# Retention value and gate products moved between the rotated projections of a hybrid decoder layer, block scores folded into the compressed-values product, token-major values in one product of 256 columns

### Which function is being tuned?

```python
xn = rms_norm(x, ln1_w)
(nq, nkc, nvc, nks, nvs, nkw, nvw, ngate, rq, rk, rv, rg) = split(xn @ w_in)   # 1024 -> 2840
# NSA, 8 query heads of 64 in 2 groups; q, kc, ks, kw are RMS-normed and rotated
k_cmp, v_cmp = compress(kc), compress(vc)       # blocks of 32, stride 16; silu inside
p_cmp = masked_softmax(q @ k_cmp.T / 8)
o_cmp = p_cmp @ v_cmp
p_slc = sum over the group's 4 heads of p_cmp @ overlap     # 32 block scores; the top 8 blocks are selected
o = sigmoid(g0) * o_cmp + sigmoid(g1) * o_sel + sigmoid(g2) * o_win
# retention, 4 heads; rq and rk are rotated without a norm
y = group_norm(retention(rope(rq), rope(rk), rv))
mix = concat(o, silu(rg) * y)
h = x + mix @ w_out
out = h + square(relu(rms_norm(h) @ w_up)) @ w_down         # 1024 -> 4096 -> 1024
```

### What was edited?

- Step `rv` moves into k = 0 to 3, `kvg` to k = 5 to 8, `rg` into k = 7 to 10; `rv` and `rg` now all use PSUM bank 7, which `vc` and `kvg` use too. The transposes of the feed-forward input move to k = 11 and 12. The weight order becomes S0, S4, S1, S2, S3, S5.
- `kvg` computes both groups of values in one product of 256 strided columns.
- The overlap matrix stands beside the compressed values, so one product of 97 columns gives output, block scores and denominator; the bank is released after the scores are read. Two constants are loaded after the initial memsets.

```diff
-            keys += [(n, k) for k in ("S0", "S1", "S2", "S3", "S4", "S5", "CK", "CV")]
+            keys += [(n, k) for k in ("S0", "S4", "S1", "S2", "S3", "S5", "CK", "CV")]
...
                 for k in range(NTASK + 2):
                     yield ("proj", n, k)
                     if k == 4:
                         yield ("vc", n)
-                    if k in (3, 4, 10):
+                    if k in (4, 10):
                         yield ("wfree", (n, KEY[k]))
                     yield ("rope_norm", n, k - 1)
+                    if k < 4:
+                        yield ("rv", n, k)
+                        if k == 3:
+                            yield ("wfree", (n, "S0"))
+                            yield ("wfree", (n, "S4"))
+                    if 5 <= k < 9:
+                        yield ("kvg", n, k - 5)
+                        if k == 8:
+                            yield ("wfree", (n, "S2"))
                     if 7 <= k < 11:
-                        yield ("kvg", n, k - 7)
+                        yield ("rg", n, k - 7)
                         if k == 10:
-                            yield ("wfree", (n, "S2"))
-                    if k >= 11:
-                        yield ("rv", n, 2 * (k - 11))
-                        yield ("rv", n, 2 * (k - 11) + 1)
-                        if k == 12:
-                            yield ("wfree", (n, "S4"))
+                            yield ("wfree", (n, "S5"))
+                    if k >= 11 and n > 0:
+                        yield ("T", n - 1, "h", 2 * (k - 11))
+                        yield ("T", n - 1, "h", 2 * (k - 11) + 1)
                     yield ("rope", n, k - 2)
...
-                for t in range(4):
-                    yield ("rg", n, t)
-                    if n > 0:
-                        yield ("T", n - 1, "h", t)
-                yield ("wfree", (n, "S5"))
...
                     for kc in range(8):
-                        pe.matmul(bank[7][:, 0:128], T8[0][:, kc, ts_], w[:, kc, 128:256],
-                                  start=kc == 0, stop=kc == 7, skip_group_check=True)
-                    for kc in range(8):
-                        pe.matmul(bank[7][:, 128:256], T8[0][:, kc, ts_], w[:, kc, 384:512],
+                        pe.matmul(bank[7][:, 0:256].rearrange("p (v d) -> p v d", v=2), T8[0][:, kc, ts_],
+                                  w[:, kc, :].rearrange("p (v two d) -> p v two d", v=2, two=2)[:, :, 1],
                                   start=kc == 0, stop=kc == 7, skip_group_check=True)
...
-                    b = (7, 0, 2, 1)[t]
+                    b = 7
...
-                    b = ring("A")
+                    b = 7
...
-                    if kind == "c_pv":
-                        b2 = ring("A")
-                        pe.wait_ge(*evac[b2])
-                        psl3 = bank[b2][:, 0:132].rearrange("p (q e) -> p q e", q=4)
-                        for qs in range(4):
-                            mm = pe.matmul(psl3[:, qs, :], pt[:, qs * 128:(qs + 1) * 128], ovl, start=qs == 0,
-                                           stop=qs == 3, skip_group_check=True)
-                        tok["psl", n, g, r] = b2
...
                         dve.tensor_tensor(dst, o3[:, :, 0:64], scale, ALU.mult).then_inc(*up("dve_branch"))
+                        dve.tensor_tensor(sctmp, o3[:, :, 64:96], rdi[x].unsqueeze(2).broadcast_to([128, 4, 32]),
+                                          ALU.mult).then_inc(*up("dve_branch"))
                         evac[b] = at("dve_branch")
-                        dve.tensor_tensor(sctmp, psl3[:, :, 0:32], rdi[x].unsqueeze(2).broadcast_to([128, 4, 32]),
-                                          ALU.mult).then_inc(*up("dve_branch"))
-                        evac[b2] = at("dve_branch")
...
+                    pool.wait_ge(*tok["init"])
                     for g in range(2):
                         pool.dma_start(ksT[64:96, g, :], cd["c_E"]).then_inc(*up("const_sw", 16))
+                        pool.dma_start(vcmp_aug[:, g, 64:97], cd["c_ovl"]).then_inc(*up("const_sw", 16))
```

More of the change, by code:

```diff
@@ L125, in build @@
         trigt = sb("trigt", [128, 128], BF16)
-        ovl = sb("ovl", [128, 33], BF16)
         selbias = sb("selbias", [128, 16, 32], F32)
@@ L154, in build @@
         vcmpT = sb("vcmpT", [64, 2, 128], BF16)
-        vcmp_aug = sb("vcmp_aug", [128, 2, 66], BF16)
+        vcmp_aug = sb("vcmp_aug", [128, 2, 98], BF16)
         state = sb("state", [64, 4, 128], F32)
@@ L649, in pe_program @@
                     b = tok["acc", n, g, r]
-                    o3 = bank[b][:, 0:260].rearrange("p (q e) -> p q e", q=4)
-                    v = {"c_pv": vcmp_aug[:, g, 0:65], "w_pv": vw_aug[:, kt, g, 0:65], "s_pv": vs_aug[:, kt, g, 0:65]}
+                    e = 97 if kind == "c_pv" else 65
+                    o3 = bank[b][:, 0:4 * e].rearrange("p (q e) -> p q e", q=4)
+                    v = {"c_pv": vcmp_aug[:, g, 0:97], "w_pv": vw_aug[:, kt, g, 0:65], "s_pv": vs_aug[:, kt, g, 0:65]}
                     pe.wait_ge(*tok["exp", (n, g, r, kt), kind[0]])
@@ L1057, in dve_program @@
                     b = tok["acc", n, g, r]
-                    o3 = bank[b][:, 0:260].rearrange("p (q e) -> p q e", q=4)
+                    e = 97 if stage == "c" else 65
+                    o3 = bank[b][:, 0:4 * e].rearrange("p (q e) -> p q e", q=4)
                     dst = o_nsa[:, :, r * 64:(r + 1) * 64]
@@ L1065, in dve_program @@
                     dve.wait_ge(*tok["pv", n, g, r])
-                    dve.tensor_scalar(rd[x], o3[:, :, 64], 1e-30, None, ALU.max).then_inc(*up("dve_branch"))
+                    dve.tensor_scalar(rd[x], o3[:, :, e - 1], 1e-30, None, ALU.max).then_inc(*up("dve_branch"))
                     dve.wait_ge(*at("dve_branch"))
@@ L1073, in dve_program @@
                     if stage == "c":
-                        b2 = tok["psl", n, g, r]
-                        psl3 = bank[b2][:, 0:132].rearrange("p (q e) -> p q e", q=4)
                         dve.tensor_tensor(dst, o3[:, :, 0:64], scale, ALU.mult).then_inc(*up("dve_branch"))
+                        dve.tensor_tensor(sctmp, o3[:, :, 64:96], rdi[x].unsqueeze(2).broadcast_to([128, 4, 32]),
+                                          ALU.mult).then_inc(*up("dve_branch"))
                         evac[b] = at("dve_branch")
-                        dve.tensor_tensor(sctmp, psl3[:, :, 0:32], rdi[x].unsqueeze(2).broadcast_to([128, 4, 32]),
-                                          ALU.mult).then_inc(*up("dve_branch"))
-                        evac[b2] = at("dve_branch")
                         dve.wait_ge(*at("dve_branch"))
@@ L1219, in pool_program @@
                     for dst, key in ((rt, "c_rt"), (onesb, "c_ones"), (cmpmask, "c_cmpmask"),
-                                     (trile, "c_trile"), (trigt, "c_trigt"), (ovl, "c_ovl")):
+                                     (trile, "c_trile"), (trigt, "c_trigt")):
                         pool.dma_start(dst, cd[key]).then_inc(*up("const_sw", 16))
+                    pool.wait_ge(*tok["init"])
                     for g in range(2):
                         pool.dma_start(ksT[64:96, g, :], cd["c_E"]).then_inc(*up("const_sw", 16))
+                        pool.dma_start(vcmp_aug[:, g, 64:97], cd["c_ovl"]).then_inc(*up("const_sw", 16))
                     pool.dma_start(pek, pek_d).then_inc(*up("const_sw", 16))
```

### What does the profiler show before the change?

The page is one execution under the profiler, slowest core; times in us unless marked ns, Lnnn a source line. Parts: engine busy times, 40 slices in busy tenths (PEclk is TensorE's granted clock), DMA queues, the critical chain, the costliest instruction groups (busy, mean ns, idle before and its releaser), DMA issues.

```text
span 2262.7 us, 45634 instructions; the slowest of 8 cores (2252.8 to 2262.7 us)
## 1 busy us (share of the span) xinstructions
PE 1936.2 (86%) x14192; PEld 1023.2 (45%) x14192; DVE 1092.0 (48%) x2810; ACT 1190.7 (53%) x2497; POOL 45.4 (2%) x70
## 2 busy tenths in 40 slices
PE   3557879898898987989889988989889898898899
PEld 1334444444444444545444444444444444454444
DVE  6456744447443474333846474444744347433312
ACT  3245556544665445755564455644466554666451
POOL 2100011100000000000000000000000000000000
PEclk9856989999999998999999999999999999999999
DMA  9960399964222541214443344225422254222533
GB/s 183 166 161 2 112 205 187 202 227 168 78 101 76 177 168 66 106 66 151 150 145 131 131 159 159 102 87 177 168 85 94 75 180 147 76 76 76 187 135 127
DMA packets 74851, 298.02 MB, mean 132 GB/s; under 512 B 8896, under 2 KB 29504, under 8 KB 49024
## 3 DMA queue, kind: packets, MB, share of 16 engines
q1 hardware_dynamic: 42912, 240.55, 30.5%
q0 software_dynamic: 31712, 54.56, 12.7%
HBM read 279.39 MB, written 43.52 MB: 143 GB/s over the span
## 4 chain that ended last, share of the span: by engine, by line
PE 65%; DVE 11%; ACT 9%; issue 8%; DMA 5%; DVEq 0%; POOL 0%; ACTq 0%; POOLq 0%; SPq 0%
PE pb L753 19%; PE pb L769 19%; PE pb L636 5%; PE pb L658 4%; PE pb L737 3%; ACT sb_PT L889 2%; DMA sb_WS<-w_in 2%; PE pb L532 2%; PE pb L477 2%; PE pb L544 2%; PE pb L461 2%; ACT sb_relu_t L923 2%; PE pb L622 1%; DVE sb_xh L1163 1%; ACT sb_tokb L800 1%
## 5 line engine op out<-in xcount | busy, mean ns | idle before, releaser
L889 ACT ACTIVATE sb_PT<-pb 128x512 bf16<-128x512 f32 (+3 forms) x1056 | 462.6, 484 | 327.9 <-PE pb L658 199.1
L753 PE MATMUL pb<-sb_T,sb_WS 128*128 128x512 bf16 x2048 | 508.0, 396 | 25.0 <-ACT sb_PT L889 6.8
L769 PE MATMUL pb<-sb_WS,sb_actT 128*128 128x512 bf16 x2048 | 483.0, 383 | 5.1 <-DVE sb_xh L1171 3.8
L1171 DVE TENSOR_TENSOR sb_xh<-sb_xh,pb 128x512 f32<-128x512 f32 x256 | 174.9, 686 | 385.7 <-PE pb L769 384.6
L753 PEld LDWEIGHTS pb<-sb_T,sb_WS 128*128 128x128 bf16 x2048 | 197.4, 101 | 260.2 <-issue 75.8
L769 PEld LDWEIGHTS pb<-sb_WS,sb_actT 128*128 128x128 bf16 x2048 | 195.2, 98 | 223.2 <-issue 16.3
L923 ACT ACTIVATE sb_relu_t<-pb 128x512 f32<-128x512 f32 x256 | 152.7, 597 | 215.0 <-PE pb L753 212.8
L636 PE MATMUL pb<-sb_QT,sb_ksT 96*128 96x512 bf16 (+3 forms) x640 | 216.2, 357 | 3.5 <-ACT sb_QT L897 1.4
L658 PE MATMUL pb<-sb_vs_aug,sb_PT 128*128 128x65 bf16 x2176 | 169.0, 194 | 23.4 <-ACT sb_PT L889 21.7
L658 PEld LDWEIGHTS pb<-sb_vs_aug,sb_PT 128*128 128x128 bf16 x2176 | 132.3, 98 | 120.0 <-issue 46.3
L928 ACT ACTIVATE sb_actT<-sb_relu_t 128x512 bf16<-128x512 f32 x256 | 161.2, 630 | 27.1 <-ACT sb_relu_t L923 0.4
(11 more groups left out here) (172 smaller groups left out, 2384.8 us busy)
## 6 DMA issues: line engine op xcount, KB each, us to landing
sb_WS<-kept SPq DMA_DIRECT2D x175, 1024.0 KB, 5.8
kept<-sb_WS POOLq DMA_DIRECT2D x25, 1024.0 KB, 12.1
sb_xh<-x SPq DMA_DIRECT2D x32, 512.0 KB, 5.1
out<-sb_xh SPq DMA_DIRECT2D x32, 512.0 KB, 3.1
sb_xs<-x SPq DMA_DIRECT2D x28, 512.0 KB, 3.9
sb_WS<-w_up POOLq DMA_DIRECT2D x8, 1024.0 KB, 18.0
sb_WS<-w_down POOLq DMA_DIRECT2D x8, 1024.0 KB, 18.7
sb_WS<-w_in POOLq DMA_DIRECT2D x5, 1024.0 KB, 22.8
```

The costliest lines, as they stand in the source:

```text
L753: mm = pe.matmul(bank[b], w[:, kc, fs * 128:(fs + 1) * 128], T8[1][:, kc, :], start=kc == 0, stop=kc == 7, skip_group_check=True)
L769: mm = pe.matmul(bank[b], actT[fc % 4][:, fs, t * 128:(t + 1) * 128], w[:, fs, nh * 512:(nh + 1) * 512], start=fc % 2 == 0 and fs == 0, st ...
L889: act.activation(PT[slot][:, lo:hi], bank[b][:, lo:hi], AF.Exp, scale=0.125).then_inc(*up("act_exp"))
L1171: dve.tensor_tensor(dst, dst, bank[b], ALU.add).then_inc(*up("dve_res"))
```

### What were the times without the change?

| | |
|---|---|
| time, median of 3 | 2263.14 us (2261.14 to 2400.34) |
| profiled execution | time 2264.75 us, span 2262.7 us on its slowest core |
| PE (TensorE) busy | 1936.2 us, 86% |
| ACT (ScalarE) busy | 1190.7 us, 53% |
| DVE (VectorE) busy | 1092.0 us, 48% |
| chain of work that ended last | PE 65%, DVE 11%, ACT 9%, issue 8%, DMA 5% |
| table loads of ScalarE | 8 each at the Sigmoid of `kvg` (L858), the Silu of `rg` (L870) and the first Exp of attention (L889), and one at the start; 1283 ns each |

### What was expected?

TensorE was taken as the limit, waiting in the projections, with VectorE nearly as full. Seven tiles about 6.5 us later give +45 us, less 10 us for the scores +35 us: 2298 us, range 2245 to 2335.

### What happened to the run time?

New time over old: 1.034, so slower.

The changed kernel takes 2341.56 us against 2265.52 us, medians of 4 runs each; the ratio is 1.034, with a 95% interval of 1.0313 to 1.0368. It is slower by 76 us, and 6.6 us above the top of the stated range. In some executions the cores of one die run at a lower clock and the time is several per cent longer; the ratios leave these out, so where a median and a ratio differ, the ratio counts.

What follows compares the result with a forecast made beforehand.

Steps and rivals of the forecast that it cites:

- Nine loads a tile: ScalarE, gates and Silu interleaved between Ln and Exp: nine table switches a tile instead of three, 6 x 1.283 = 7.7 us.
- About 8 us of TensorE waits a tile: Steps k = 5 to 10: values and gates share bank 7, each product waiting until ScalarE empties it; about 8 us.
- 10 us for the scores: Merged scores: 16.5 us of TensorE work removed, about 10 counted, for the wider product and the bank's later release.
- the value products' gain: Values computed in one 256-column product: saves about 1 us a tile.
- the start of the attention: Compression behind VectorE's last rotations and four late feed-forward transposes comes about 6 to 7 us later; seven tiles, +45 us.
- the fill wins: Retention products fill TensorE's projection waits, up to 51 us; bank-7 waits of about 8 us a tile cost as much.
- The strongest way to the other side: Loads hide in ScalarE's idle time, waits of 51 us shrink about two thirds, scores add 10 us: about 2219 us.

### Why was the prediction right in direction and wrong in size?

**The main cause.** Most of the 76 us by which the changed kernel is slower comes from ScalarE's table loads, which lie between products that pass through one PSUM bank. With the gates and the retention gate copied instead of passed through Sigmoid and Silu, and with 16 loads left of 72, it took 2281.86 us instead of 2341.56; with all loads kept and only the gate products moved to two other banks, 2282.94 us. Either gives back 56 to 60 us.

The trace of the changed kernel shows one turn of that queue (timeline of one tile, rows between left out; start and duration in us, in brackets the idle time before and what ended it):

```profile
835.50 1.28 ACT L853 ACT_TABLE_LOAD   x1
...
837.00 1.28 ACT L836 ACT_TABLE_LOAD   x1
...
840.04 1.28 ACT L853 ACT_TABLE_LOAD   x1
...
841.67 3.57 PE L546 MATMUL pb<-sb_WS,sb_T 128*128 128x512 bf16 x8 [3.33 <-ACT sb_gates L853]
845.04 0.63 PE L510 MATMUL pb<-sb_qnb,sb_rt 128*128 128x512 bf16 x1
845.33 1.28 ACT L865 ACT_TABLE_LOAD   x1 [3.80 <-PE pb L546]
845.46 2.96 PE L481 MATMUL pb<-sb_T,sb_WS 128*128 128x512 bf16 x8
845.78 0.69 DVE L1001 TENSOR_TENSOR sb_t<-pb,sb_cs 128x512 f32<-128x512 f32 x1 [4.16 <-PE pb L510]
...
851.66 1.89 PE L546 MATMUL pb<-sb_WS,sb_T 128*128 128x512 bf16 x8 [2.18 <-ACT sb_gates L853]
853.38 0.38 PE L510 MATMUL pb<-sb_qnb,sb_rt 128*128 128x512 bf16 x1
853.60 1.89 PE L481 MATMUL pb<-sb_T,sb_WS 128*128 128x512 bf16 x8
```

TensorE stands still for 3.33 us until ScalarE has loaded Sigmoid and emptied bank 7; then ScalarE stands still for 3.80 us until the gate product is there, and only then loads Silu. ScalarE's idle time does not hide this load, which starts only behind the wait. VectorE waits 4.16 us at the same place.

**Right: the number of loads and the waits they make.** Nine loads a tile were forecast, and 72 in eight tiles ran. About 8 us of TensorE waits a tile were forecast; those ahead of gate and value products until ScalarE had emptied the bank sum to (40.7 + 0.9 + 14.7 + 0.5) / 8 = 7.1 us.

**Right in the sum: the merged products.** The sum had 10 us for the scores; the value products' gain, about 1 us a tile, was named but not added. With the old order and both merged products, the ratio to the kernel before is 0.9957, about 10 us for both together.

**Wrong in size: the start of the attention, put 6 to 7 us later a tile.** It came 11.8 us later in the tile looked at (70.79 against 58.98 us from the first projection to the first score). Over the seven tiles behind the first the difference is 85 us; less 10 us for the merged products, that is 75 of the 76 us. The largest missing term found is TensorE's clock. I had stepped through the stage at the durations of before, when the granted clock in these projections was 1.00. In the changed kernel it falls to 0.50 (1.2 instead of 2.4 GHz) at 840.80, within the wait of 3.33 us, and again at 864.70, within one of 5.05 us ahead of the transposes, each time for 6.8 us. The three products behind the first wait took 3.57, 0.63 and 2.96 us where others of their kind take 1.89, 0.38 and 1.89, 3.0 us more, and the next steps wait for them. In the second stretch VectorE, on which the compression then waits, is busy for 6.65 of 6.80 us, so there the slower products cost nothing that the trace shows. By an estimate from this one tile, seven times 3.0 us are 21 us, with which the forecast of 2298 would have been about 2319. Of the other 2.3 us, 1.1 are the first normalisation on VectorE, which comes 8.55 us after the first projection instead of 7.46 because retention products go ahead; 1.2 us were not isolated.

The first of these drops, 35 us into the stretch, goes with the waits for ScalarE: in the same tile with the gate products in other banks, or with the copies, the granted clock is 1.00 over the first 50 us.

The Trainium skill, "TensorE: Matmul & The Clock Gate", section "HAM oscillation — how this bites in real kernels", describes this for a loop that waits for DMA in every round: the wait drops the clock, and the next products run at half rate. This trace agrees for waits on ScalarE and VectorE, with 0.50 behind both.

**Wrong in kind: "the fill wins" as much as the loads cost.** The waits ahead of the rotation and norm products did fall, from 51.1 to 7.6 us, but no version gained from it. They were waits for VectorE and ScalarE. From its first normalisation to the first score VectorE has about 42 us of work in each version read, and in the kernel before that stretch is 51.5 us long. With gates and retention gate copied and the transposes moved forward, the order takes 2271.67 us, level with the 2272.05 us of its control, the kernel before with the same copies, although the control lacks the merged products; and the stretch is 52.99 us. The strongest way to the other side, 2219 us if the loads hid in idle time, was not reached either: with the gate products in other banks the kernel took 2282.94 us, about as long as with the copies, and this is still above the time before.

**The rest.** By the ratios the order costs 87 us beside the kernel with the old order and the same merged products (1.034 / 0.9957). With the copies on both sides it costs about 19: it is some 10 us slower than its control (1.0084 / 1.0042), which lacks the 10 us of the merged products. So the loads between the products come to about 68 us, an estimate by difference. It is more than the 58 us that the copies gave back, because without the Silu of the retention gate the compression's Silu loads its own table, with TensorE waiting. Of the 19, the later first normalisation is about 8 us over seven tiles, and the four transposes at the end about 5 by the ratios (10 by the medians), which is not clear of the intervals. What remains was not isolated; with the copies and the early transposes the compressions still run at a clock of 0.50, for 9.04 us.

### What carries over to other kernels?

Before filling an engine's waits with other work, ask who ends them: if another engine has nearly the whole stretch full of work, the waits only move. When work is interleaved, list the function of each ScalarE instruction in its new order and count the changes of table; a load is cheap where nothing waits and dear between the product and the release of the only bank that the next product can use. When a function is left out to test what its load costs, count the loads again: the next function of that table may load it in a worse place. And step through a new order with the clock in mind: a wait inside a dense stretch, here of 3.33 us, may be paid a second time in slower products behind it, here 3.0 us.

### What did the hardware show that was not expected?

- A table load takes 1.283 us, and the one ahead of the Silu starts only once the wait for the product is over (3.80 us of idle time, then the load), so here idle time does not prefetch it. The Trainium skill, "ScalarE: Activation LUTs", section "What ACT_TABLE_LOAD costs", gives about 1283 ns for the load, which the trace confirms, and about 1380 ns more for a drain, which it does not show: the load at 835.50 follows its predecessor, which ends at 835.49, and the next instruction starts at 836.79.
- The granted clock fell to 0.50 in a stretch in which TensorE was 83% busy up to then (29.17 of 35.23 us), in a wait of 3.33 us, and stayed there for 6.8 us while TensorE worked 5.93 of them.
- A product of 97 columns costs little more than one of 65: 256 of them are busy for 22.3 us against 18.7, 3.6 us more, where 256 separate products of 33 columns took 16.5. One product of 256 columns in place of two of 128 saves only 5.9 of 39.0 us.
